# Mixer of a two-layer trunk: first tile's decay ahead of the last input slab, second Gram product on another bank, two announcements instead of one, one weighting a step forward

### What does this kernel compute?

```python
proj = xn @ w_in[i]                    # 28 slabs of 128 columns in the kernel
# per DeltaNet head, N chunks of C = 64
gc = jnp.cumsum(g, axis=-1)
decay = jnp.exp(jnp.where(incl, gc[..., :, None] - gc[..., None, :], -jnp.inf))
L = jnp.where(strict, jnp.einsum('bhncd,bhnsd->bhncs', kb, k) * decay, 0.0)
A = L + jnp.eye(C)
sol = triangular_solve(A, [v * beta, kb * exp(gc)])      # u, w
intra = jnp.where(incl, jnp.einsum('bhncd,bhnsd->bhncs', q, k) * decay, 0.0)
def step(S, xs):
    v_new = ui - wi @ S
    o = qd @ S + ai @ v_new
    S = S * exp(gl) + kd.T @ v_new
# attention, per head and block of 128 queries
w = softmax(s0) - lam * softmax(s1);  o_da = w @ v
h = h + concat([o_da, o_gdn]) @ w_out[i]
...                                    # experts (PEER) and a gated embedding follow
```

### Which lines change?

Four things are changed in the mixer. The decay columns of tile 0 go to bank 7 and are issued ahead of the last slab of the input projection (n = 27); ScalarE's exponentials for them come ahead of its eviction of that slab, and the transposes no longer wait for that eviction. "qk" goes to bank 3, the bank of the recurrence's outputs; it no longer waits for `low_made`, "lowt" waits for `low_made` instead of `intra_made`, and `output_of` waits for `intra_made`. u and w get one increment of `uw_ready` each. `weighted(u - 1)` goes from step 4 to step 3.

```diff
+        def decay_bank(t):
+            return 7 if t == 0 else 2
 ...                       # ScalarE (setup() itself is only moved up)
+                        nc.scalar.activation(egc_b[t % 2][:], heads(decay_bank(t)), ACT.Exp).then_inc(S["dec_ready"], 1)
 ...
+                    if n == 27:
+                        setup(0, "dec_t")
+                        setup(0, "dec")
                     if n >= EARLY:
                         act.wait_ge(s_used, n + 1)
 ...
-                        act.wait_ge(S["uw_ready"], t + 1)
+                        act.wait_ge(S["uw_ready"], 2 * t + 2)
                         nc.scalar.activation(w_tr[:], heads(7), ACT.Copy).then_inc(S["uw_copied"], 1)
 ...
-                for i in range(4):
-                    nat_copy(i)
-                setup(0, "dec_t")
-                setup(0, "dec")
-                for i in range(4, 12):
+                for i in range(12):
                     nat_copy(i)
 ...                       # TensorE
+                def decay_columns(t):
+                    for hd in range(H):
+                        col = gsm[:, 6, t * H + hd:t * H + hd + 1]
+                        last = nc.tensor.matmul(heads(decay_bank(t))[:, hd, :], col.to_broadcast([P, P]), tri,
+                                                start=True, stop=True)
+                    last.then_inc(S["gcb_ready"], 1)
 ...
                 for n in range(24, 28):
                     norm_spread(pe, "qk", 2 * H, range(2 * (n - 24), 2 * (n - 24) + 2))
+                    if n == 27:
+                        pe.wait_ge(S["gate_dve"], 7)
+                        decay_columns(0)
                     win_slab(n)
-                pe.wait_ge(S["gate_dve"], 7)
                 pe.wait_ge(S["conv_done"], 12)
-                pe.wait_ge(S["win_evac"], S_OUT - EARLY)
+                pe.wait_ge(S["win_evac"], S_OUT - EARLY - 1)
                 pe.wait_ge(S["norm_used"], used_seen("qk") + 2 * H)
                 def nat(i):
                     if i >= 2:
                         pe.wait_ge(S["nat_copied"], i - 1)
+                    elif i == 1:
+                        pe.wait_ge(S["dec_ready"], 3)
 ...
+                    elif k == 3 and t > 0:
+                        weighted(u - 1)
                     elif k == 4:
-                        if t > 0:
-                            weighted(u - 1)
                         scores_of(u + 1)
 ...                       # setup on TensorE
                         if part == "kk":
                             pe.wait_ge(S["dec_ready"], 3 * t + 2)
-                        else:
-                            pe.wait_ge(S["low_made"], t + 1)
+                        elif t > 1:
+                            pe.wait_ge(S["og_copied"], 2 * t - 2)
+                        out = heads(2 if part == "kk" else 3)
 ...
-                        pe.wait_ge(S["intra_made"], t + 1)
+                        pe.wait_ge(S["low_made"], t + 1)
                         for hd in range(H):
-                            last = nc.tensor.transpose(out[:, hd, :], low64[:, hd, :], ident)
+                            last = nc.tensor.transpose(heads(2)[:, hd, :], low64[:, hd, :], ident)
 ...
-                            pair(h, heads(6), 2 * h, inv_b, vbeta)
+                            last = pair(h, heads(6), 2 * h, inv_b, vbeta)
+                        last.then_inc(S["uw_ready"], 1)
 ...                       # output_of
                         pe.wait_ge(S["qdec_ready"], t + 1)
+                        if more:
+                            pe.wait_ge(S["intra_made"], t + 2)
 ...
-                setup(0, "gcb")
                 for i in range(4):
                     nat(i)
                 setup(0, "kk")
+                pe.wait_ge(S["win_evac"], S_OUT - EARLY)
                 for i in range(4, 8):
                     nat(i)
 ...                       # VectorE: the exponents read heads(decay_bank(t)), intra reads heads(3)
-                        dve.wait_ge(S["uw_ready"], t + 1)
+                        dve.wait_ge(S["uw_ready"], 2 * t + 1)
                         V.tensor_copy(u_sb[:], heads(6)).then_inc(S["uw_copied"], 1)
```

More of the change, by code:

```diff
@@ L709, in decay_step, with setup @@
                         nc.scalar.activation(gsm[:, 9, :], gsm[:, 8, :], ACT.Exp).then_inc(ga, 1)
+                def setup(t, part):
+                    if part == "dec_t":
+                        act.wait_ge(S["arg_ready"], 2 * t + 1)
+                        nc.scalar.activation(dec_t[:], dec_t[:], ACT.Exp).then_inc(S["dec_ready"], 1)
+                    elif part == "dec":
+                        act.wait_ge(S["arg_ready"], 2 * t + 2)
+                        nc.scalar.activation(egc_b[t % 2][:], heads(decay_bank(t)), ACT.Exp).then_inc(S["dec_ready"], 1)
+                        nc.scalar.activation(dec[:], dec[:], ACT.Exp, scale=-1.0).then_inc(S["dec_ready"], 1)
+                    else:
+                        dst, x, i = {"vbeta": (vbeta, gv_nat, 0), "kbg": (kbg, kn_nat, 11),
+                                     "kdec": (kdec[t % 2], kn_nat, 9)}[part]
+                        for hd in range(H):
+                            c = t * H + hd
+                            nc.scalar.activation(dst[:, hd, :], x[:, t, hd, :], ACT.Copy, scale=gsm[:, i, c:c + 1]
+                                                 ).then_inc(S["kdec_ready" if part == "kdec" else "rhs_ready"], 1)
                 for n in range(28):
@@ L1250, in setup @@
                     ts = slice(t * P, (t + 1) * P)
[L1251 to L1257, removed]
+                    if part in ("kk", "qk"):
                         if part == "kk":
                             pe.wait_ge(S["dec_ready"], 3 * t + 2)
-                        else:
-                            pe.wait_ge(S["low_made"], t + 1)
+                        elif t > 1:
+                            pe.wait_ge(S["og_copied"], 2 * t - 2)
+                        out = heads(2 if part == "kk" else 3)
                         rhs = gkt if part == "kk" else gqt
@@ L1343, in invert @@
                     if s == 10 and t + 1 < NT:
-                        setup(t + 1, "gcb")
+                        decay_columns(t + 1)
                 def recur(t, k):
@@ L1792, in setup @@
                             col = gsm[:, 14, t * H + hd:t * H + hd + 1]
-                            i = V.scalar_tensor_tensor(dst[:, hd, :], heads(2)[:, hd, :], col, consts[:, mask:mask + P],
+                            i = V.scalar_tensor_tensor(dst[:, hd, :], heads(decay_bank(t))[:, hd, :], col, consts[:, mask:mask + P],
                                                        ALU.subtract, ALU.add)
@@ L1805, in setup @@
                         dve.wait_ge(S["gram_ready"], 2 * t + 2)
-                        V.tensor_tensor(intra[t % 2][:], heads(2), dec_t[:], ALU.mult).then_inc(S["intra_made"], 1)
+                        V.tensor_tensor(intra[t % 2][:], heads(3), dec_t[:], ALU.mult).then_inc(S["intra_made"], 1)
                     elif part == "pow_m":
```

### Where does the old version spend its time?

The page is one execution under the profiler, slowest core; times in us unless marked ns, Lnnn a source line. Parts: engine busy times, 40 slices in busy tenths (PEclk is TensorE's granted clock), DMA queues, the critical chain, the costliest instruction groups (busy, mean ns, idle before and its releaser), DMA issues.

```text
span 3499.7 us, 59685 instructions
## 1 busy us (share of the span) xinstructions
PE 3421.7 (98%) x19944; PEld 3233.5 (92%) x19944; DVE 2780.1 (79%) x5688; ACT 1570.3 (45%) x2511; POOL 1140.7 (33%) x860
## 2 busy tenths in 40 slices
PE   8999999999999999999999899999999999999998
PEld 6877799999999999999988778999999989999997
DVE  6358588888997888888773776788899978898886
ACT  4344433337775333333443444333377743333333
POOL 0000012217775345444100000222277742554450
PEclk9999999999999999999999999999999999999999
DMA  4200244448999999999432003444599999999992
GB/s 147 78 24 1 76 142 148 142 164 309 343 341 361 357 370 393 379 374 381 155 103 79 7 1 101 149 149 148 190 319 345 338 355 355 378 390 378 383 366 89
DMA packets 266843, 814.19 MB, mean 233 GB/s; under 512 B 24880, under 2 KB 107056, under 8 KB 263088
## 3 DMA queue, kind: packets, MB, share of 16 engines
q1 hardware_dynamic: 93168, 339.06, 26.9%
q0 software_dynamic: 73728, 268.47, 20.9%
q10 hardware_dynamic: 99776, 204.50, 16.3%
HBM read 709.17 MB, written 102.76 MB: 232 GB/s over the span
## 4 chain that ended last, share of the span: by engine, by line
PE 91%; DVE 5%; ACT 1%; DMA 1%; issue 1%; POOL 0%; ACTq 0%; DVEq 0%; SPq 0%
PE bank L455 26%; PE bank L456 26%; PE bank L457 26%; PE bank L1511 5%; PE bank L1275 2%; DMA gath<-u_rows,rows_of 1%; PE bank L514 1%; PE bank L1467 1%; PE bank L490 1%; PE bank L1204 0%; DVE at_s L1720 0%; PE bank L1187 0%; DVE wlo L452 0%; PE bank L1377 0%; PE bank L1374 0%
## 5 line engine op out<-in xcount | busy, mean ns | idle before, releaser
L452 DVE TENSOR_TENSOR wlo<-raw,whi 128x1024 fp32r<-128x1024 f32 x628 | 794.6, 1266 | 408.5 <-ACT whi L406 372.7
L455 PE MATMUL bank<-act_hi,whi 128*128 128x384 f32 (+1 forms) x2848 | 1009.6, 354 | 2.9 <-ACT stage L988 2.2
L456 PE MATMUL bank<-act_lo,whi 128*128 128x384 f32 (+1 forms) x2848 | 998.1, 350 | 0.0
L457 PE MATMUL bank<-act_hi,wlo 128*128 128x384 f32 (+1 forms) x2848 | 997.9, 350 | 0.0
L406 ACT ACTIVATE whi<-raw 128x1024 fp32r<-128x1024 f32 x628 | 665.9, 1061 | 724.8 <-PE bank L457 703.1
L455 PE MATMUL bank<-w_hi,whi 128*128 128x384 f32 x2048 | 685.3, 335 | 0.0
L457 PE MATMUL bank<-w_hi,wlo 128*128 128x384 f32 x2048 | 684.1, 334 | 0.0
L456 PE MATMUL bank<-w_lo,whi 128*128 128x384 f32 x2048 | 684.0, 334 | 0.0
L622 POOL TENSOR_TENSOR onehot<-onehot,cidx 128x800 f32<-128x800 f32 x56 | 124.0, 2245 | 1415.3 <-DVEq L2037 1415.3
L455 PEld LDWEIGHTS bank<-act_hi,whi 128*128 128x128 f32 x2848 | 536.9, 189 | 35.4 <-ACT stage L988 2.6
L456 PEld LDWEIGHTS bank<-act_lo,whi 128*128 128x128 f32 x2848 | 536.6, 188 | 31.3
(11 more groups left out here) (322 smaller groups left out, 3866.4 us busy)
## 6 DMA issues: line engine op xcount, KB each, us to landing
raw<-slabs SPq DMA_DIRECT2D x636, 512.0 KB, 5.2
hidden_dram<-hst ACTq DMA_DIRECT2D x256, 192.0 KB
gates_dram<-stage ACTq DMA_DIRECT2D x24, 2048.0 KB
h_sb<-hidden_dram ACTq DMA_DIRECT2D x64, 768.0 KB
g_sb<-gates_dram ACTq DMA_DIRECT2D x32, 1536.0 KB
gath<-u_rows,rows_of POOLq DMA_INDIRECT x256
gath<-slabs,rows_of POOLq DMA_INDIRECT x256
res<-x_t SPq DMA_DIRECT2D x2, 1024.0 KB, 6.9
```

Of the source, the lines that this page charges most:

```text
L452: nc.vector.tensor_tensor(wlo[k][:], raw[k][:], whi[k][:].bitcast(F32), ALU.subtract).then_inc(s_slab_lo, 1)
L455: nc.tensor.matmul(out, a_hi, b_hi, start=first, stop=False)
L456: nc.tensor.matmul(out, a_hi, b_lo, start=False, stop=False)
L457: return nc.tensor.matmul(out, a_lo, b_hi, start=False, stop=last)
```

### How fast was the old version?

| what | value |
|---|---|
| time, median of 3 runs | 3504.62 us (3503.69 to 3507.18) |
| the profiled execution, its own time | 3501.72 us |
| its span in the trace | 3499.7 us |
| TensorE (PE) busy | 3421.7 us, 98% of the span |
| VectorE (DVE) busy | 2780.1 us, 79% |
| ScalarE (ACT) busy | 1570.3 us, 45% |
| chain that ended last, by engine | PE 91%, DVE 5%, ACT 1%, DMA 1%, issue 1% |

### What did the forecast say?

The prediction took TensorE, busy for 98% of the span, to bound the kernel. Its terms, 2.6 + 1.5 + 1.5 = 5.6 us a layer, 11.2 us in two, took 3504.6 to about 3493.5 us, range 3489.5 to 3499.

### Faster or slower?

The changed kernel takes 3492.54 us (median of 11 runs, 3489.44 to 3500.20) against 3505.83 us before (11 runs beside them, 3498.50 to 3513.44). The forecast was 3493.5 us, 11.2 us less.

What follows compares the result with a forecast made beforehand.

Steps and rivals of the forecast that it cites:

- The first tile's decay ahead of the last slab: Setup of tile 0: stalls of 0.89 us for the eviction and 1.69 us for exponentials close, saving about 2.6 us a layer.
- The transpose ahead of `intra`: Recurrence: the triangle's transpose stalled three times for `intra`, 1.7 us together; 1.5 us of it counted as saved a layer.
- The weighting a step forward: Inversion: it fills the step with the `inv_b` stalls, 2.1 us in four waits; tile 0's stays, 1.5 us a layer saved.
- u announced apart: Ahead of the first value products: gives nothing, since VectorE's own order holds TensorE's 1.17 us stall for u.

### Why was the prediction right?

The cause is TensorE's stalls in the mixer. It works through one stream in program order and was busy for 98% of the span before, so a closed stall moves everything behind it. From the norm spread ahead of the last input slab to the warm-up of the output projection (groups of TensorE products that bound the mixer), the first layer took 169.04 us before and 163.07 us after; twice 5.97 us is 11.9 us, and the measured gain is 11.6 us (8.1 to 14.7). That the forecast of 11.2 us came so close is in part luck: of its three terms for a layer two were small, by 0.4 and 0.3 us, and one was large by 0.4, and the measured interval is 6.6 us wide.

- **The first tile's decay ahead of the last slab: 2.6 us a layer forecast, 3.01 measured.** The forecast added the two stalls that it closes, 0.89 us for the eviction and 1.69 us for the exponentials. With this part alone the kernel took 3498.08 us against 3505.97, and the setup fell by 3.01 us. The term was small by 0.4 us, because a closed stall gave more than the idle time that the profile shows for it: from the norm spread to the first transposes 1.11 us were won (9.27 to 8.16), from there to the Gram product 1.80 us (4.12 to 2.32). A group behind a stall also takes longer itself: the eight products of that Gram took 1.16 us behind one, and 1.06 us without. The slab's eviction, now behind the exponentials, opened no new stall.
- **The transpose ahead of `intra`: 1.5 us a layer forecast, 3 x 0.38 = 1.14 measured.** The forecast was that the transpose of the triangle no longer stalls for `intra` (0.57 us a tile), and that "the output products wait for `intra` instead, with the transpose's time already spent". So it came: VectorE starts `intra` equally late in both kernels behind a tile's first value products (w times the state, which open the recurrence), 5.84 us before and 5.83 us after, and the output products follow its end, with the transpose now ahead of them. The size was off. The output products start 0.45 us earlier in the tile (6.62 instead of 7.07 us behind the first value products), of which 0.38 us is left at the next inversion: they take 1.00 us to the next group instead of 0.93. What the forecast left out is the stall of 0.35 us for `low` ahead of the second Gram product. It went too, but TensorE then came to the second value products before VectorE had made the state and waited 0.38 us there. These start 4.95 us behind the first ones in both kernels, so this exchange gave nothing. With this part alone the same 0.38 us stall came and the same 0.38 us were won. First layer, timeline (first and second value products, the state, `intra`, the transpose from `low`, the output products), before:

```profile
234.08 1.09 PE L1354 MATMUL bank<-state,pw 128*64 128x128 f32 x8 [1.17 <-DVE u_sb L1868]
...
239.03 1.06 PE L1354 MATMUL bank<-state,pw 128*64 128x128 f32 x8
...
239.92 0.68 DVE L1806 TENSOR_TENSOR intra<-bank,dec_t 128x512 f32<-128x512 f32 x1
...
240.66 0.65 PE L1269 MATMUL bank<-consts,low 128*128 128x128 f32 x4 [0.57 <-DVE intra L1806]
...
241.15 1.00 PE L1374 MATMUL bank<-qdec,state 128*128 128x64 f32 x8
```

The full change:

```profile
231.56 1.09 PE L1364 MATMUL bank<-state,pw 128*64 128x128 f32 x8 [1.17 <-DVE u_sb L1880]
...
235.25 1.11 DVE L1873 SCALAR_TENSOR_TENSOR state<-state,egc_b,bank 128x128 f32<-128x128 f32 x4
...
236.51 1.06 PE L1364 MATMUL bank<-state,pw 128*64 128x128 f32 x8 [0.38 <-DVE state L1873]
...
237.39 0.68 DVE L1818 TENSOR_TENSOR intra<-bank,dec_t 128x512 f32<-128x512 f32 x1
237.50 0.66 PE L1278 MATMUL bank<-consts,low 128*128 128x128 f32 x4
...
238.18 1.08 PE L1386 MATMUL bank<-qdec,state 128*128 128x64 f32 x8
```

- **The weighting a step forward: 1.5 us a layer forecast, 3 x 0.61 = 1.83 measured.** It fills the 0.51 us in which TensorE waited for `inv_b`, and the products behind it follow on without a break; here too a closed stall gave 0.10 us more than its idle time. With this part alone 0.62 us a tile was won. The inversion's later copies brought no new stall.
- **u announced apart: nothing forecast, nothing measured.** When the change was run with one announcement for u and w, as before, no stretch moved by more than 0.02 us. VectorE was busy up to its copy of u in any case: the exponents, then a weighting, then the copy. When the copy was put ahead of that weighting, the stall of 1.17 us closed and the kernel took 3486.08 us. The Trainium skill, "PSUM — Partial Sum Buffer", section "Engine vs sequencer instructions", calls VectorE's queue strict first in, first out; these traces agree, as the copy ran 1.17 us sooner (33.21 against 34.38 us behind the first value products of the tile before) by its place in the program alone.
- **The gain reaches the end.** The early decay alone and the change without it gave 7.4 and 5.3 us, together 12.7 against 11.6. What lies behind the mixers, the experts above all, takes nothing of it back that these times show, but its length differs from run to run: from the first layer's warm-up to the second layer's last norm spread it took 1561.0 us in the profile of before, 1567.8 in that of after, and 1563.5 to 1567.8 in those of six kernels with parts of the change or variants of it, none of which touches it. From the second layer's warm-up to the end of the span it was 1406.8 us before and 1409.6 after. With 6.8 us more in the one and 2.9 us more in the other, the two profiled spans differ by only 1.9 us. The profile of before happens to be the shortest of the eight between the mixers; that the change doesn't lengthen this part itself rests on the times of many runs, which show the whole gain of the mixers. TensorE's waits of 700 to 1880 us, before and then after, show where some of it lay:

```profile
PE bank L455 <- DVE p_lo L2173: 2.2, 1, 2.2
PE bank L514 <- DVE rs L536: 1.4, 1, 1.4
```

```profile
PE bank L458 <- DVE p_lo L2185: 4.0, 1, 4.0
PE bank L458 <- ACT hst L933: 2.2, 1, 2.2
...
PE bank L458 <- DVE w_lo L2175: 1.1, 1, 1.1
```

What makes these waits longer in one run than in another stays open.

### What carries over to other kernels?

Where one in-order engine sets the time, a change is priced by the stalls it closes on that engine, and each moved wait has to be followed to the next one that can end last: closing a wait of 0.35 us for one operand here only opened one of 0.38 us for another that VectorE makes later. A wait that moves behind other work gives that work's time and no more. A semaphore raised earlier helps only if the engine that waits for it is free; where that engine is busy with other work up to the wait, move its work, not the semaphore. When a gain is a third of a per cent and runs differ by as much, read it from the stretch that was changed, bounded by the same instructions in both traces, and take the total from many runs.

### What did the runs show of the hardware?

TensorE's granted clock fell for a moment inside the mixer in eight of the sixteen mixers that the eight profiles show, at different places and in six of the eight kernels, that of before among them; each time the mixer took 1.4 to 1.6 us longer. Four of the falls lie in the setup of tile 0 and four where the recurrence goes over into the inversion.

The four in the setup bear on the change. They are in the second layer of the four kernels whose decay columns come behind the slab, and each begins at the first Gram product, right behind its wait of 1.69 us for ScalarE's exponentials. The kernel before, second layer:

```profile
1935.74 1.93 PE L1264 MATMUL bank<-gkt 128*128 128x128 f32 x8 [1.69 <-ACT egc_b L765]
```

In the first layer this group took 1.16 us. The four kernels with the early decay don't have that wait and show no fall there, so in these profiles the second layer's setup fell from 22.85 to 18.28 us, by 4.57 us and not 3.01. The forecast had no term for this. Yet the same wait brought no fall in the first layer, there is one profile of each kernel, and the full change's own profile has its fall three tiles later, for 1.44 us; whether the change lowers the number of falls over many runs is not shown.

For a fall of the other kind, in the kernel with u copied ahead of the weighting, windows of 2 us, columns: stretch, its length, busy time of PE, PEld, DVE, ACT and POOL, granted clock, DMA share, GB/s:

```profile
240.00:242.00 2.00, 2.00 (x17) 1.76 (x16) 1.35 (x5) 0.00 (x0) 0.00 (x0) 1.00 0.00 0
242.00:244.00 2.00, 2.00 (x16) 1.86 (x16) 1.74 (x5) 0.38 (x1) 0.00 (x0) 0.88 0.00 0
244.00:246.00 2.00, 2.00 (x11) 2.00 (x11) 0.08 (x1) 0.49 (x1) 0.00 (x0) 0.50 0.00 0
246.00:248.00 2.00, 2.00 (x16) 2.00 (x15) 2.00 (x4) 0.60 (x1) 0.00 (x0) 0.76 0.00 0
```

A granted clock of 0.50 is 1.2 GHz, and 32 products of 128 columns took 5.22 us there where they otherwise take 3.89. Here the engine had not been idle just before: it is busy for 2.00 of 2.00 us in the slices ahead of the fall. It had run the recurrence's products, many of them only 64 columns wide. The Trainium skill, "TensorE: Matmul & The Clock Gate", section "What's actually happening", knows two states of the clock, half and full; the 0.50 agrees, with the values between as slices in which it changed.
